# Ten weight slots in place of eight, constants inside the x block, a split last weight tile, and the output group in two column halves with two stores

## What was changed

- `RAW` goes from 8 to 10: each tile load now waits for the units of the tile ten ahead of it.
- The `const` block (98 KB, a transfer of its own on ScalarE's queue) becomes the last columns of the x block, and those who waited for it wait for the x block.
- `rb`, `onehot` and `bc` are issued by ScalarE and no longer by GpSimd; the buffer for transfers issued by GpSimd shrinks to 1024 bytes.
- The last weight tile is loaded as two transfers, one for each unit, each with a semaphore of its own.
- The matmuls of `out` take 256 columns each and fill two banks: the left column half of both row halves, then the right. VectorE adds the residual to the left half while the right is still computed, and SyncE stores each half in a transfer of its own.

In the diff, hunks that only follow these in names of inputs are left out.

```diff
--- before.py
+++ after.py
@@ -24,9 +24,10 @@
 QT = GC // P
 HK = 2
 UNITS = 2
-RAW = 8
+RAW = 10
 UC = HK * GC
 GAP = 128
+LEFT = GC // 2
 HEADS, KVH, HD = 16, 4, 64
 HH = HEADS // HALVES
 MH, MHD = 4, 256
@@ -216,7 +217,7 @@
     def dram(name, shape):
         return nc.dram_tensor(name, shape, F32, kind="ExternalInput").ap()
 
-    x_own_t = dram("in_x_own_t", (P, XS + PRM))
+    x_own_t = dram("in_x_own_t", (P, XS + PRM + CONST))
     x_rest_t = dram("in_x_rest_t", (P, KT, REST))
     x_own_rows = dram("in_x_own", (P, GC))
     mem = dram("in_mem", (P, 2, D))
...
@@ -248,8 +248,7 @@
             return lambda name, off_kb, shape, dt=F32: place(name, shape, dt, at=at + int(off_kb * 1024))
 
         raw = place("raw", [P, RAW, UNITS * UC])
-        xs_prm = place("xs_prm", [P, XS + PRM])
-        const = place("const", [P, CONST])
+        xs_prm = place("xs_prm", [P, XS + PRM + CONST])
         bm_raw = place("bm_raw", [KT, GC])
         stat = place("stat", [P, 160])
         ssm_par = place("ssm_par", [P, 18, ST])
@@ -336,6 +335,7 @@
 
         xs = xs_prm[:, 0:XS].rearrange("p (k n) -> p k n", n=CHUNK)
         prm = xs_prm[:, XS:XS + PRM]
+        const = xs_prm[:, XS + PRM:]
         ident = const[:, 0:P]
         lag = const[:, CC_LAG:CC_LAG + CHUNK]
         ones = prm[:, PC_ONE:PC_ONE + 1].broadcast_to([P, P])
@@ -355,10 +355,11 @@
 
         s_raw = [sem(f"s_raw{n}") for n in range(RAW)]
         s_mm = sem("s_mm")
+        s_last, s_left, s_half = sem("s_last"), sem("s_left"), sem("s_half")
         s_act_evac, s_dve_evac = sem("s_act_evac"), sem("s_dve_evac")
 
         s_own, s_rest, s_mem = sem("s_own"), sem("s_rest"), sem("s_mem")
-        s_const, s_rb, s_bm = sem("s_const"), sem("s_rb"), sem("s_bm")
+        s_rb, s_bm = sem("s_rb"), sem("s_bm")
         s_line, s_bias, s_bc, s_xres, s_out = sem("s_line"), sem("s_bias"), sem("s_bc"), sem("s_xres"), sem("s_out")
 
         xo_act = Steps(sem("xo_act"), [("sq", 1)])
@@ -506,6 +507,10 @@
                 if t >= RAW:
                     sp.wait_ge(s_mm, UNITS * (t - RAW + 1))
                 src = stream[t, :, 0:UNITS * UC] if t < shared else w_out[t - shared]
+                if t == TILES - 1:
+                    sp.dma_start(raw[:, t % RAW, 0:UC], src[:, 0:UC]).then_inc(s_raw[t % RAW], 16)
+                    sp.dma_start(raw[:, t % RAW, UC:], src[:, UC:]).then_inc(s_last, 16)
+                    return
                 sp.dma_start(raw[:, t % RAW, :], src).then_inc(s_raw[t % RAW], 16)
 
             sp.dma_start(xs_prm[:, :], x_own_t).then_inc(s_own, 16)
@@ -517,9 +522,11 @@
             sp.dma_start(x_rest[:, :, :], x_rest_t).then_inc(s_rest, 16)
             for t in range(X_AFTER, TILES):
                 load(t)
+            sp.wait_ge(s_half, 1)
+            sp.dma_start(out[:, 0:LEFT], o_rows[:, 0:LEFT]).then_inc(s_out, 16)
             sp.wait_ge(*evacuated("out"))
-            sp.dma_start(out, o_rows[:, :]).then_inc(s_out, 16)
-            sp.wait_ge(s_out, 16)
+            sp.dma_start(out[:, LEFT:], o_rows[:, LEFT:]).then_inc(s_out, 16)
+            sp.wait_ge(s_out, 32)
 
         @block.tensor
         def _(pe):
@@ -558,9 +565,20 @@
                     for b in g.before:
                         pe.wait_ge(*evacuated(b.name, b.j))
                 t, n0 = unit // UNITS, unit % UNITS * UC
-                pe.wait_ge(s_raw[t % RAW], (t // RAW + 1) * 16)
+                if unit == len(units) - 1:
+                    pe.wait_ge(s_last, 16)
+                else:
+                    pe.wait_ge(s_raw[t % RAW], (t // RAW + 1) * 16)
                 w = [raw[:, t % RAW, n0 + k * GC:n0 + (k + 1) * GC] for k in range(HK)]
                 first, final = i == 0, i == g.units - 1
+                if g.name == "out":
+                    for b, c in ((g.banks[0], slice(0, LEFT)), (Y_BANK, slice(LEFT, GC))):
+                        for h in range(HALVES):
+                            last = pe.matmul(acc[half[h], b, c], m_t[:, i, :], w[h][:, c], start=first, stop=final)
+                        if final and c.start == 0:
+                            last.then_inc(s_left, 1)
+                    last.then_inc(s_mm, 1)
+                    return
                 if g.kind == "own":
                     y = stationary.get(g.name, xs)
                     for h in range(HALVES):
@@ -612,7 +630,7 @@
                     b = t - MEM_TR
                     if b == 0:
                         pe.wait_ge(s_mem, 16)
-                        pe.wait_ge(s_const, 16)
+                        pe.wait_ge(s_own, 16)
                         pe.wait_ge(*xo_dve.after("xs"))
                     if b >= 4:
                         pe.wait_ge(*mem_columns(b - 4))
@@ -856,6 +874,8 @@
             def steps(t):
                 if t == MEM_TR:
                     act.dma_start(bm_raw[:, :], b_merge).then_inc(s_bm, 16)
+                    act.dma_start(rb[:, :], rel_bias).then_inc(s_rb, 16)
+                    act.dma_start(onehot[:, :], const_onehot).then_inc(s_rb, 16)
                 if t - MEM_TR - 1 in range(0, WT, 2):
                     b = t - MEM_TR - 1
                     act.wait_ge(*mn_pe.after("tr", b))
@@ -989,6 +1009,8 @@
                                                   side_flat[0:CHUNK, :], ACT.Copy), f"copy{b}")
                     if t == at + 5:
                         act.wait_ge(*hs_pe.after(f"sum{b}"))
+                        if b == 3:
+                            act.dma_start(bc[:, :], ssm_bc).then_inc(s_bc, 16)
                         act.wait_ge(s_mm, group["vm", 0].done)
                         for a in range(2):
                             h = slice(a * CHUNK, (a + 1) * CHUNK)
@@ -1019,7 +1041,6 @@
                         act.wait_ge(*ss_pe.after("bu1"))
                         columns(mt_act, "cols", two_halves(m_t[:, WT * j:WT * (j + 1), :]), halves_of(side[:, 2 + j, :]), 0.5)
 
-            act.dma_start(const[:, :], const_block).then_inc(s_const, 16)
             act.wait_ge(s_own, 16)
             xo_act.inc(act.activation(sq_flat[:, 0:XS], xs_prm[:, 0:XS], ACT.Square), "sq")
             for t in range(LAST):
@@ -1064,6 +1085,10 @@
                     ins = dve.scalar_tensor_tensor(g_rows[:, :], glu_t[:, :], 1.0, acc[:, group["ga", 0].banks[0], :],
                                                    ALU.add, ALU.mult)
                 else:
+                    if g.name == "out":
+                        dve.wait_ge(s_xres, 16)
+                        dve.wait_ge(s_left, 1)
+                        dve.tensor_tensor(o_rows[:, 0:LEFT], a[:, 0:LEFT], x_res[:, 0:LEFT], ALU.add).then_inc(s_half, 1)
                     dve.wait_ge(s_mm, g.done)
                     if g.name == "cc":
                         dve.wait_ge(*evacuated("ch"))
@@ -1076,8 +1101,7 @@
                         ins = dve.tensor_tensor(by_head(mq[:, :]), acc[:, g.banks[0]:g.banks[1] + 1, 0:MHD],
                                                 by_head(mz[:, :]), ALU.mult)
                     elif g.name == "out":
-                        dve.wait_ge(s_xres, 16)
-                        ins = dve.tensor_tensor(o_rows[:, :], a, x_res[:, :], ALU.add)
+                        ins = dve.tensor_tensor(o_rows[:, LEFT:], acc[:, Y_BANK, LEFT:], x_res[:, LEFT:], ALU.add)
                     else:
                         ins = dve.tensor_copy(dict(mq=mq, cb=cb, aq=aq)[g.name][:, :], a)
                 ins.then_inc(s_dve_evac, 1)
@@ -1299,8 +1323,6 @@
 
         @block.gpsimd
         def _(pool):
-            pool.dma_start(rb[:, :], rel_bias).then_inc(s_rb, 16)
-            pool.dma_start(onehot[:, :], const_onehot).then_inc(s_rb, 16)
             gains = lambda n: prm[:, PC_G:PC_G + KT].rearrange("p (t a) -> p t a", a=1).broadcast_to([P, KT, n])
             pool.wait_ge(*xo_act.after("sq"))
             xo_pool.inc(pool.tensor_tensor(xs, xs, gains(CHUNK), ALU.mult), "g")
@@ -1359,7 +1381,6 @@
             spread = lambda v: v.rearrange("p (t a) -> p t a", a=1).broadcast_to([P, ST, CHUNK])
             lags = lag.rearrange("p (a n) -> p a n", a=1).broadcast_to([P, ST, CHUNK])
             phase, whole = cosines, sines
-            pool.wait_ge(s_const, 16)
             pool.wait_ge(*xr_dve.after("x"))
             link(tt(phase[:, :, :], spread(sp_("frac")), lags, ALU.mult), "phase")
             link(ts(whole[:, :, :], phase[:, :, :], ROUND, None, ALU.add), "phase")
@@ -1415,8 +1436,6 @@
                 table(b)
             pool.wait_ge(*sw_act.after("kss"))
             rsqrt(pool, rs_pool, "k", stat[:, 64:68], stat[:, 144:148], stat[:, 152:156], stat[:, 60:64], 1.0 / HD)
-            pool.wait_ge(*hs_pe.after("sum3"))
-            pool.dma_start(bc[:, :], ssm_bc).then_inc(s_bc, 16)
             pool.wait_ge(s_bc, 16)
 
             for a in range(2):
@@ -1492,7 +1511,7 @@
     from concourse.bass_utils import run_bass_kernel_spmd
 
     a = {n: np.asarray(v) for n, v in inputs.items()}
```

(7 more changed lines are left out.)

## The computation

```python
xn = rmsnorm(x, norm_g[l]); memn = rmsnorm(mem, mem_norm_g[l])
(s_u, s_z, c_h, c_b, c_c, c_z, a_q, a_k, a_v, a_z, m_q, m_z) = jnp.split(xn @ w_in[l], split_at, axis=-1)
y_ssm = ssm_branch(s_u, lam_re[l], ..., d_skip[l], w_glu[l]) * jax.nn.silu(s_z)
y_conv = conv_branch(c_h, c_b, c_c, conv_w[l]) * jax.nn.silu(c_z)
y_att = swa_branch(a_q, a_k, a_v, attn_q_g[l], attn_k_g[l], sinks[l], rel_bias) * jax.nn.silu(a_z)
y_mem = mem_branch(m_q, memn, w_mem_kv[l], mem_q_g[l], mem_k_g[l]) * jax.nn.silu(m_z)
merged = jnp.zeros_like(x)
for bi, yb in enumerate((y_ssm, y_conv, y_att, y_mem)):
    gate = jax.nn.sigmoid(xn @ w_merge[l, bi] + b_merge[l, bi])
    merged = merged + gate * (yb @ w_branch[l, bi])
x = x + merged @ w_out[l]
```

## Where the time went without the edit

| what | value |
|---|---|
| time, median of 3 runs | 705.16 us (704.72 to 705.61) |
| the profiled execution's own time | 703.67 us |
| its span, core 7 (slowest), from first to last instruction | 701.9 us |
| spans of the 8 cores | 688.9 to 701.9 us |
| TensorE busy, core 7 | 636.1 us (91%) |
| bytes moved by core 7, mean rate | 229.82 MB, 327 GB/s |
| chain that ended last | PE 62%, DMA 35% |
| weight tile load, median from issue to landing | 19.0 us (`in_stream`), 22.3 us (`in_w_out`) |
| store of the result, issue to landing | 2.0 us |

### One profiled run, no edit

One profiled execution on the slowest core, in us unless ns is written; L12 is line 12 of the kernel. 1 busy time (PEld: TensorE's weight loads), 2 busy tenths in 40 slices (PEclk: granted clock), 3 DMA queues, 4 the chain that ended last, 5 costly groups with the idle time before them and its releaser, 6 DMA issues.

```text
span 701.9 us, 6860 instructions; the slowest of 8 cores (688.9 to 701.9 us)
## 1 busy us (share of the span) xinstructions
PE 636.1 (91%) x2950; PEld 233.7 (33%) x2950; DVE 126.4 (18%) x193; ACT 77.1 (11%) x137; POOL 148.7 (21%) x203
## 2 busy tenths in 40 slices
PE   1899979999999999999998999989996989877786
PEld 0233323333333334443533454422332423211121
DVE  3010003140062000000000000021068581200100
ACT  1030002000200072000002212201000000100000
POOL 5203030000393010032000111059347350000000
PEclk9999988888888889999999999999998988888888
DMA  8999999999999998999999999999999999999994
GB/s 255 338 341 345 335 329 341 345 345 342 333 340 319 289 326 275 290 304 324 338 344 342 341 335 343 344 340 343 331 336 341 335 346 339 342 338 343 342 339 180
DMA packets 32238, 229.82 MB, mean 327 GB/s; under 512 B 4016, under 2 KB 4160, under 8 KB 4688
## 3 DMA queue, kind: packets, MB, share of 16 engines
q1 hardware_dynamic: 31104, 226.86, 95.8%
q0 software_dynamic: 208, 1.60, 0.7%
q10 hardware_dynamic: 896, 0.93, 0.6%
HBM read 229.10 MB, written 0.27 MB: 327 GB/s over the span
## 4 chain that ended last, share of the span: by engine, by line
PE 62%; DMA 35%; issue 1%; SPq 1%; ACT 0%; DVE 0%
DMA raw<-in_stream 32%; PE acc L567 28%; PE acc L601 17%; PE acc L580 4%; DMA raw<-in_w_out 3%; PE side L673 2%; PE side L710 2%; PE acc L590 2%; PE acc L584 2%; PE side L701 1%; PE acc L574 1%; PE side L762 1%; SPq L509 1%; PE side L622 0%; PE side L647 0%
## 5 line engine op out<-in xcount | busy, mean ns | idle before, releaser
L567 PE MATMUL acc<-raw,xs_prm 128*64 128x512 f32 x960 | 249.2, 660 | 17.3 <-DMA raw<-in_stream 11.3
L567 PEld LDWEIGHTS acc<-raw,xs_prm 128*64 128x64 f32 x960 | 66.9, 147 | 172.3 <-issue 140.4
L601 PE MATMUL acc<-raw,m_cols 128*128 128x512 f32 x128 | 65.2, 657 | 2.2 <-DMA raw<-in_stream 2.2
L601 PE MATMUL acc<-raw,x_own 128*128 128x512 f32 x96 | 51.2, 630 | 0.5 <-DMA raw<-in_stream 0.5
L601 PEld LDWEIGHTS acc<-raw,m_cols 128*128 128x128 f32 x128 | 24.9, 205 | 41.1 <-issue 41.1
L601 PE MATMUL acc<-raw,x_lo 128*128 128x512 f32 x64 | 36.8, 659 | 0.5 <-DMA raw<-in_stream 0.5
L580 PE MATMUL acc<-raw,xs_prm 128*64 128x512 f32 x128 | 32.9, 611 | 1.8 <-DMA raw<-in_stream 1.1
L1379 POOL TENSOR_TENSOR tab<-decay,cosines 128x512 f32<-128x512 f32 x4 | 5.1, 1266 | 130.3 <-PE side L701 82.8
L429 POOL TENSOR_SCALAR stat<-stat 128x2 f32<-128x2 f32 (+2 forms) x5 | 1.0, 196 | 134.8 <-DVE stat L1172 85.6
L1258 DVE TENSOR_TENSOR_SCAN own_w<-ssm_par,own_z 128x64 f32<-128x64 f32 x64 | 26.7, 490 | 2.3 <-POOL own_z L1462 2.3
L601 PEld LDWEIGHTS acc<-raw,x_own 128*128 128x128 f32 x96 | 18.5, 199 | 23.6 <-issue 22.5
(11 more groups left out here) (285 smaller groups left out, 514.4 us busy)
## 6 DMA issues: line engine op xcount, KB each, us to landing
raw<-in_stream SPq DMA_DIRECT2D x204, 1024.0 KB, 19.0
raw<-in_w_out SPq DMA_DIRECT2D x8, 1024.0 KB, 22.3
mem_rows<-in_mem SPq DMA_DIRECT2D x1, 2048.0 KB, 18.7
x_rest<-in_x_rest_t SPq DMA_DIRECT2D x1, 1536.0 KB, 25.4
bc<-in_ssm_bc POOLq DMA_DIRECT2D x1, 1536.0 KB, 13.0
xs_prm<-in_x_own_t SPq DMA_DIRECT2D x1, 600.0 KB, 6.7
bias<-line_dram ACTq DMA_DIRECT2D x2, 256.0 KB, 10.9
x_res<-in_x_own ACTq DMA_DIRECT2D x1, 256.0 KB, 9.0
```

What stands on the lines that cost most here:

```text
L567: last = pe.matmul(acc[half[h], g.banks[0], :], y[:, i, :], w[h], start=first, stop=final and not g.gate)
L601: last = pe.matmul(acc[:, b, :], a, w[k], start=kt == 0, stop=kt == g.kts - 1)
```

## Timing with the edit

Run time went down by 1.0%.

The changed kernel takes 697.67 us (median of 6 runs, 696.42 to 700.6), the kernel before 705.15 us (6 runs, 704.72 to 706.37): 7.5 us less, a ratio of 0.9896 with a 95% interval of 0.9874 to 0.9918. The profiled execution took 697.98 us, with a span of 696.0 us on core 1, its slowest.

What follows compares the result with a forecast made beforehand. The prediction saw core 7 alternate between weights arriving at about 342 GB/s and a TensorE at lower clock that holds loads up. Savings of 6.3 + 1.2 + 0.3 = 7.8 us gave 697.4 us, range 693.5 to 701.5 us.

Steps and rivals of the forecast that it cites:

- the ring's term: Weight ring, thirteenth to nineteenth slice: two more slots let loads run two tiles further before stalling; 6.3 us saved, at most 7.2.
- The split of the last tile: End of the kernel: the first unit's matmuls, half of 2.35 us, run before the second unit lands; 1.2 us saved.
- The half addition and the store: End of the kernel: VectorE adds only the right half, about half of 0.69 us, 0.3 us saved; the store gives nothing.
- The narrower matmuls of the output group: Matmuls of `out`: TensorE's extra work hides behind loads.
- The small loads and the constants: Moving the small loads removes no bytes and lies off the path: zero.
- The risk that I named: TensorE without pauses stays at its lower clock through four slices, work grows some 12 us, 709 us; 5% slower.

## Looking back

### Why the prediction was right, and in which step it missed

**The main cause of the 7.5 us.** The two further ring slots account for 6 to 7 us of them. With eight slots and all other parts of the change the kernel took 704.34 us against 704.43 us of the kernel before. With ten slots and the last tile, the last addition and the store as before (the old tail) it took 698.32 us, 6.1 us less than before; with the whole change, 697.67 us. The slots pay only where TensorE falls behind the weights: with some 65 us of its work left out, ten slots and eight gave 693.49 and 693.44 us.

**How two slots turn into 6 to 7 us.** On a core whose granted clock is low (0.81 to 0.83) between about 100 and 250 us, TensorE is busy almost without a pause to 350 us (249.8 of 250 us on the slowest core before), and the weights come faster than it uses them. Once the ring is full, a load starts only when TensorE frees a slot, and the transfers fall from about 342 GB/s to as little as 275. These losses are final, since afterwards TensorE waits for weights again: 30 times and 24.2 us in all from 350 to 690 us on the slowest core of the changed kernel. The ring's depth is how far the transfers may run on before that happens. Two tiles of 1 MB at 342 GB/s are 6.1 us. In the slices the transfers lacked 13.7 us before and lack 6.8 us now. The ends of all cores in the compared runs say the same:

```
mean granted clock of the core     eight slots (all else changed)         ten slots (changed kernel)
0.89 to 0.92                       700.8 us, 30 cores                     693.9 us, 34 cores
0.93 to 0.96                       690.3 us, 24 cores (688.4 to 701.7)    690.4 us, 12 cores (688.3 to 696.3)
0.965 and above                    688.1 us, 2 cores                      688.5 us, 2 cores
```

These are medians of the cores' spans: 6.9 us on the cores with the lowest clock, almost nothing on the others. The middle row has a few late cores, because the mean over the whole span hides when the clock was low. Two cores of the kernel before show it (window, its length, then TensorE's busy us; the third figure from the end is the granted clock, the last one GB/s). First core 3, mean clock 0.945, which ended at 701.5 us:

```profile
100.00:200.00 100.00, 98.88 (x280) 32.37 (x278) 23.34 (x24) 10.54 (x24) 12.28 (x31) 0.83 1.00 340
200.00:250.00 50.00, 50.00 (x170) 18.13 (x168) 11.57 (x9) 4.79 (x10) 17.84 (x4) 0.81 0.95 317
...
350.00:650.00 300.00, 261.72 (x1698) 101.98 (x1694) 70.89 (x115) 32.77 (x62) 81.02 (x69) 0.98 1.00 338
```

Then core 5, mean clock 0.948, which ended at 688.9 us:

```profile
100.00:200.00 100.00, 94.06 (x322) 32.24 (x320) 29.06 (x26) 10.56 (x24) 21.86 (x31) 1.00 1.00 341
200.00:250.00 50.00, 47.32 (x188) 18.03 (x186) 6.82 (x8) 14.17 (x16) 10.05 (x3) 1.00 1.00 336
...
350.00:650.00 300.00, 266.63 (x1662) 100.25 (x1658) 71.32 (x116) 32.83 (x62) 81.03 (x69) 0.93 1.00 339
```

In these traces only a low clock early on costs much. In the profiled runs of the four kernels with all of TensorE's work, the cores with 0.81 to 0.83 from 100 to 250 us ended at 698.9 to 702.3 us with eight slots (ten cores) and at 692.2 to 696.0 us with ten (six cores). The others ended at 688.9 to 692.8 us (six cores) and at 688.4 to 692.3 us (ten cores). The time is that of the slowest core, and in all but one of the runs of these four kernels some core had a mean clock under 0.92. In that one, of the kernel before, no core had a mean clock under 0.949; it took 694.04 us.

**The size of the ring's term: right.** I had put 6.3 us, between 6.1 (two tiles at the full rate) and 7.2 us (two tiles at 290 GB/s). Measured were 6.1 us, from the kernel before to ten slots with the old tail, and 704.34 - 697.67 = 6.7 us, from eight slots to ten with all else changed.

**The split of the last tile: mis-sized.** I had put 1.2 us, half of the last tile's 2.35 us of matmuls, as if TensorE stood idle while that tile came in. On the slowest core it hardly did. One row of the kernel before, the last two tiles on TensorE, shows it:

```profile
693.90 4.78 PE L567 MATMUL acc<-raw,m_t 128*64 128x512 f32 x16 [0.72 <-DMA raw<-in_w_out]
```

The two tiles take 4.78 us. One alone lasts 2.33, so the last tile started 4.78 - 2.33 = 2.45 us after the one before it. In the changed kernel the two take 4.43 us without a wait between them, so it started about 2.10 us after. The wait in front of the last tile was about 0.35 us, and that is what the split gave. For the rest of the time TensorE was still on the last tile but one, at its granted clock of 0.81. The failing step is that I took the wait from the last tile alone and didn't look at what TensorE did just before it. The saving that I had put does appear where TensorE has caught up: on core 7 of the changed kernel only the matmuls of the tile's second half follow the last landing (start us, us, what), 1.31 us in place of 2.35.

```profile
657.22 27.40 DMA raw<-in_w_out
...
684.66 1.31 PE acc L577 x8
```

But that core ended at 688.6 us, and core 1, the slowest, at 696.0.

**The half addition and the store.** VectorE's last addition went from 0.69 to 0.42 us, 0.27 us, as put (0.3). The store, which I had counted as nothing, gave 0.3 us: from its last issue to the end of the span it was 701.9 - 699.45 = 2.45 us, and is 696.0 - 693.83 = 2.17 us. The narrower matmuls of the output group, which I had expected to be extra work hidden behind loads, added none: 18.4 us of TensorE's time against 18.6. The tail is worth 0.9 us in the traces, not 1.5: with its split tile the changed kernel needs 7.1 us from the last tile but one to the end, and 8.0 us with the old tail. The run times fit this but do not prove it: 698.32 us with the old tail, 697.67 us with the new one.

**The small loads and the constants: nothing that the runs can tell.** I had put nothing for taking the small loads off GpSimd and the constants into the x block. Eight slots with everything else changed, the new tail among it, gave 704.34 us against 704.43 us, with an interval of 1.3 us under to 5.0 us above. So a loss that hides the 0.9 us of the tail is not ruled out. The Trainium skill, DMA: Bandwidth & Descriptors, section "Issuing engines are not separate DMA queues", says that transfers started by different engines share the same 16 DMA engines and only the time to issue them is saved. By that rule moving them could change little, and within that interval the run agrees. One small difference stands in every run: the time exceeds the slowest core's span by 1.8 us in the kernel before (703.67 - 701.9) and by 2.0 us in the changed one (697.98 - 696.0) and in the one with eight slots (704.27 - 702.3). No run shows where these 0.2 us come from.

**The risk that I named did not come.** I had put 5% on TensorE keeping its lower clock through the slices where it had recovered, for 709 us. The granted clock was 0.81 to 0.82 from 100 to 250 us, 0.85 in the next 25 us and 1.00 from 275 to 350 us, as before (0.86, 1.00): its work was without a pause in both kernels there, so more weights in the ring changed nothing for it.

**The total.** 697.4 us was forecast and 697.67 us measured. The split tile was 0.85 us too high (1.2 against 0.35), the store 0.3 us too low and the ring at most 0.4 us too low. The nearness of the total owes something to these cancelling.

What stays open: why some cores are granted the low clock early on and others are not. The clocks go by pairs: in the 47 runs with every core's mean clock on record, those of cores 0 and 1, 2 and 3, 4 and 5, and 6 and 7 differ by at most 0.01. All cores run the same program; from 50 to 100 us, before the fall, TensorE of core 7 of the kernel before was busy for 44.5 of 50 us at a clock of 0.96, and that of core 5, which kept its clock until 500 us, for 44.7 of 50 us at 0.94. No run was made on it.

### What to carry to other kernels

A ring between transfers and an engine is worth its depth only over a stretch in which the engine falls behind and then catches up. Sum there what the transfers lack against their full rate; one more slot gives back about one tile at that rate (here two gave 6.1 to 6.7 us, two tiles being 6.1), and by this account no more than is left of the sum; no run here had more than ten slots. A stream that is never held up gains nothing from more slots. Where the clock differs between cores, look at when it is low and not at its mean. For a tail, don't halve the last piece of work by itself: look at how long the engine waits in front of it on the slowest core, which here was 0.35 us, and take that as the price.

### What the runs showed of the hardware

More loads in flight did not make the stream faster. With less TensorE work the landing of a tile took 28.2 us with ten slots and 22.3 us with eight, at the same time of the kernel. The full rate here was about 342 GB/s. The Trainium skill, Perfetto Trace Analysis, section "Roofline", gives 358 GB/s as a core's share of memory when both cores of a pair use it. The measured rate lies 4 to 5% under that.

The stream does not end at full rate. Core 1 of the changed kernel in windows of 1 us (the last two columns are the busy share of the transfer engines and GB/s):

```profile
685.00:686.00 1.00, 1.00 (x10) 0.47 (x6) 0.00 (x0) 0.00 (x0) 0.00 (x0) 0.81 0.77 311
686.00:687.00 1.00, 0.75 (x8) 0.41 (x8) 0.00 (x0) 0.00 (x0) 0.00 (x0) 0.81 0.23 94
687.00:688.00 1.00, 1.00 (x10) 0.60 (x8) 0.00 (x0) 0.00 (x0) 0.00 (x0) 0.81 0.25 94
688.00:689.00 1.00, 0.82 (x8) 0.26 (x6) 0.00 (x0) 0.00 (x0) 0.00 (x0) 0.81 0.13 53
689.00:690.00 1.00, 1.00 (x9) 0.61 (x10) 0.00 (x0) 0.00 (x0) 0.00 (x0) 0.81 0.07 29
690.00:691.00 1.00, 1.00 (x10) 0.66 (x8) 0.00 (x0) 0.00 (x0) 0.00 (x0) 0.81 0.06 25
```

For 5 us the 16 transfer engines are busy for a quarter of their time or less, and in the last two windows the share of 0.06 to 0.07 is what one engine of 16 makes. The Trainium skill, DMA: Bandwidth & Descriptors, section "Why a DMA increments its semaphore by 16 and not by 1", says that a transfer's engines finish independently and only the full 16 mean that all has landed. The trace agrees: the last half tile, issued at 665.0 us, took 26.4 us to land, to 691.4 us, after the last of these windows. Why the last parts come some microseconds late was not tried.
